# One pass of a two-layer hybrid attention and retention trunk on eight cores: the last block's retention state as one accumulated product, and its last two weight chunks in other buffers

## The chip, the cores and the metric

The kernel runs on one Trainium2 chip with 8 NeuronCores. Each core has TensorE (PE; its weight loads are PEld), VectorE (DVE), ScalarE (ACT), GpSimd (POOL) and SyncE (SP, which issues the DMAs here). The metric is the device time in microseconds of the slowest core, as a median of runs; lower is better.

## What is computed

Two layers run on a prompt of 1024 tokens and on a stream of 64 tokens. A layer projects the normed hidden rows with one weight, does top-256 sparse attention and retention beside each other, and adds two gated terms:

```
u = rms_norm(h) @ w_in        # a_q, a_k, a_v, a_gate, i_q, i_k, i_w, r_q, r_k, r_v, r_gate
score = sum over 8 heads of relu(i_q . i_k) * i_w;  idx = top 256 of score
attn  = softmax(q . k[idx]) @ v[idx]
ret, r = retention(r_q, r_k, r_v)        # o = (q k^T * decay) v + decayed q . r_prev
                                         # r = g^64 * r + sum_j decay(j) k_j v_j^T, chunk by chunk
h = h + [attn * silu(a_gate), ret * silu(r_gate)] @ w_out
h = h + sigmoid(rms_norm(h) @ ple_gate) * (p @ ple_proj)
```

The outputs are the hidden rows and, per layer, the keys, values, indexer keys and the final retention state r.

## The kernel before

The prompt is cut into 8 tiles of 128 rows. The first layer runs for all tiles of a core; in the second layer a core finishes only its own 64-row blocks (`ROLES`). Cores 3 and 0 own one block of the last tile each, and need keys, values and the retention state of all 8 tiles; cores 1 and 4 own one tile with 7 and 6 tiles ahead of it. These four run the branch `if solo:` (the block from L1258 on) as their last block; it is the one place that the change touches.

In it an order is written out by hand: the list `order` holds steps such as ("PJ", name, quarter), and each engine walks the same list and does its part of each step in that order. Every engine's queue is in order, so an instruction that waits holds up all that stands behind it.

- **Weights.** A chunk is 1024 x 512 of a weight, loaded as 8 pieces of 128 x 512 (`splitter`, L318). A piece n is step ("W", n): SP loads it into one of 5 staging buffers once the piece five before is used up (L364), ACT writes its high half in f16 (L369), then DVE (L376) or POOL (L383 and L385) the low half. POOL takes every second piece, and all pieces from number 44 on (`all_from=6 * KT - 4`). The chunks come in the order 3, 4, 7, 8, PLE, 9, 10, 11, 60 pieces in all; 8 and 9 are the halves of w_out, 10 and 11 those of ple_gate. `weight` and `SLOT_OF` give each chunk one of 5 slots of W16. Chunk 10 takes the slot of chunk 5 (the weight of all `rk`), chunk 11 that of chunk 6 (all `rv`), so ACT waits with their first pieces (`slot_user`, `piece`) until the last tile's rk and rv are done.
- **Projections.** ("PJ", name, q) is a quarter of one product on PE (L1877 for rk and rv of a tile, 6 matmuls of 512 columns; L418 for the own rows' ag, rq, rg, 12 matmuls of 256). An atom is one quarter with what follows it; there are 73. After rk of tile i comes DEC: DVE scales it by the decay (L1770), POOL rotates it in five operations (L1644 to L1649). After rv comes RVC: ACT copies it to SBUF. Then U: PE forms the outer product of the tile (L1957, f32), and ST: DVE adds it to the state (L1780) and multiplies the state by the decay of a tile (L1782).
- **Search.** 31 ROUND steps find the 256th largest score by bits: ACT counts signs (L1565), DVE moves the bound with two small operations. They are spread over the first 50 atoms, and the steps of the selection SEL on DVE (L1240 to L1254) over atoms 51 to 58.
- **Attention.** QK, EXP, P and V steps for four heads, with the rest of the atoms between them: the last projections, INNER (q against k of the last tile, L1965), O (its product with v, and q with the state, L1977 and L1978), then M1, MTR, OUT.
- **Norm of O and tail.** O's squares go to DVE for a sum, POOL makes the root in two operations (L1672, L1674: step MSS), DVE scales with it (L1801, step M1). U of the last tile uses the bank that O was in, so it waits for M1. MTR transposes, OUT multiplies by w_out (L418), NORM needs one more POOL operation (L1678), then GATE multiplies by chunks 10 and 11.

## Time and profile before

| | us |
|---|---|
| median of 3 runs | 1046.68 (1044.51 to 1047.86) |
| the profiled execution | 1046.28 |
| its span on core 3, the slowest | 1042.6 |
| its span on core 0 | 1034.2 |
| last block on core 3 | from 859.5 |

The busy shares on core 3 are PE 87%, DVE 68%, ACT 51%, POOL 40%. They are means over the whole program; the last block is read by itself below. Lines with L are those of the kernel before.

### The profile page before, as it was taken

The page shows a single profiled execution, that of the slowest core. Times are in us where ns is not written, and L with a number is a line of the kernel's source. Part 1 is how long each engine was busy: PE and PEld are TensorE (multiplying, and loading weights), DVE is VectorE, ACT ScalarE, POOL GpSimd, SP SyncE. Part 2 cuts the span into 40 slices and gives each one's busy share as a digit, 9 for nine tenths or more (in the row PEclk, how much of TensorE's full clock was granted, in tenths as well). Part 3 has the DMA queues.
Part 4 walks back from the last instruction along what each step waited for, and adds up shares of the span by engine and source line. Part 5 has one row for each costly group of instructions (what it writes and reads, how often), then busy time and mean ns, then how long its engine had stood idle before and what let it go on. Part 6 is the DMA issues. An engine that isn't in the chain of part 4 may idle for free. (4 is left out here: it accounts for less than half of the span.)

```text
span 1042.6 us, 16480 instructions; the slowest of 8 cores (40.2 to 1042.6 us)
## 1 busy us (share of the span) xinstructions
PE 903.0 (87%) x5902; PEld 514.1 (49%) x5902; DVE 707.6 (68%) x1458; ACT 531.5 (51%) x1019; POOL 413.2 (40%) x571
## 2 busy tenths in 40 slices
PE   1868986999899999996999998989899978889655
PEld 1543432444355555554666665644455554444344
DVE  2783886677798787874788898652556665667731
ACT  4654782896133343323676666541443444877251
POOL 1670001452344444430533342210433445788583
PEclk9999998999999999995899999999999999999888
DMA  6432211342100000203332333222733313333131
GB/s 217 142 98 65 71 31 60 112 152 71 41 11 21 11 22 11 61 1 111 122 108 83 123 125 107 87 81 81 250 125 119 114 44 96 119 120 104 61 112 34
DMA packets 54290, 91.86 MB, mean 88 GB/s; under 512 B 9520, under 2 KB 20016, under 8 KB 54192
## 3 DMA queue, kind: packets, MB, share of 16 engines
q1 hardware_dynamic: 53776, 90.55, 27.1%
q8 instruction: 52, 0.85, 0.3%
q14 instruction: 46, 0.38, 0.1%
q10 hardware_dynamic: 416, 0.09, 0.0%
HBM read 74.02 MB, written 16.52 MB: 87 GB/s over the span
## 5 line engine op out<-in xcount | busy, mean ns | idle before, releaser
L397 PE MATMUL PS<-W,H 128*128 128x512 f16 (+1 forms) x2256 | 499.0, 377 | 19.0 <-DVE U L2408 9.6
L397 PEld LDWEIGHTS PS<-W,H 128*128 128x128 f16 x2256 | 219.1, 99 | 255.9 <-DVE U L2408 11.4
L369 ACT ACTIVATE W<-U,cols 128x512 f16<-128x512 f32 (+1 forms) x168 | 114.4, 708 | 28.6 <-DMA U<-w_chunks 23.9
L383 POOL TENSOR_SCALAR U<-U,cols 128x512 f32<-128x512 f32 (+1 forms) x84 | 72.4, 862 | 108.3 <-ACT W L369 106.5
L385 POOL TENSOR_TENSOR W<-U,W 128x512 f16<-128x512 f32 x88 | 110.4, 1255 | 7.3
L1216 DVE TENSOR_SCALAR_CACHE_REDUCE KIT<-SC,cand,rank 128x384 bf16<-128x384 f32 (+1 forms) x124 | 107.8, 869 | 3.1
L1877 PE MATMUL PS<-W,H 128*128 128x512 f16 x384 | 87.1, 382 | 1.7 <-PEq L855 1.7
L376 DVE SCALAR_TENSOR_TENSOR W<-U,cols,W 128x512 f16<-128x512 f32 (+1 forms) x88 | 75.9, 879 | 16.5 <-ACT W L369 16.0
L3126 ACT ACTIVATE U<-PS 128x512 f16<-128x512 f32 (+3 forms) x96 | 46.1, 486 | 49.1 <-PE PS L3296 48.9
L1143 ACT ACTIVATE KIT<-SC,st 128x896 bf16<-128x896 f32 (+3 forms) x62 | 67.5, 1090 | 5.5 <-POOL st L1154 3.5
L3247 DVE SCALAR_TENSOR_TENSOR U<-PS,U 128x512 f16<-128x512 f32 (+3 forms) x96 | 52.7, 552 | 25.0 <-ACT U L3126 24.6
L1877 PEld LDWEIGHTS PS<-W,H 128*128 128x128 f16 x384 | 37.6, 99 | 47.5 <-issue 5.4
L2603 POOL TENSOR_TENSOR U<-U,cosT 128x1024 f32<-128x1024 f32 x8 | 18.8, 2354 | 89.4 <-DVE U L2649 89.4
L3089 ACT ACTIVATE KIT<-KIT,st 128x128 f32<-128x128 f32 (+7 forms) x64 | 49.3, 771 | 6.9 <-DVE st L3178 6.7
L3170 DVE CUSTOM_DVE_ANT_0 KIT<-PS,SC 128x128 f32<-128x128 f32 (+7 forms) x64 | 47.9, 748 | 5.6 <-PE PS L3285 5.4
L3296 PE MATMUL PS<-ident,KIT 128*128 128x128 f32 x288 | 50.1, 284 | 1.5 <-ACT KIT L3089 1.5
L3285 PE MATMUL PS<-KP,U 128*128 128x512 f16 (+3 forms) x192 | 46.1, 354 | 6.0 <-DVE st L3170 4.0
L2384 POOL TENSOR_SCALAR st<-st 128x8 f32<-128x8 f32 x8 | 1.6, 198 | 118.1 <-DVE st L2404 118.1
L2564 ACT ACTIVATE U<-PS 128x512 f32<-128x512 f32 x8 | 4.8, 597 | 84.1 <-PE PS L397 84.1
L449 DVE SCALAR_TENSOR_TENSOR H<-PS,H 128x512 f16<-128x512 f32 x64 | 42.2, 684 | 7.5 <-ACT H L443 7.3
L3312 PEld LDWEIGHTS PS<-V,U 128*128 128x128 f16 x864 | 38.6, 99 | 12.1 <-DVE U L3247 4.0
L3312 PE MATMUL PS<-V,U 128*128 128x64 f16 x864 | 41.8, 195 | 2.8 <-DVE U L3247 2.8
(301 smaller groups left out, 1472.5 us busy)
## 6 DMA issues: line engine op xcount, KB each, us to landing
U<-w_chunks SPq DMA_DIRECT2D x176, 256.0 KB, 3.1
U<-x_prompt SPq DMA_DIRECT2D x16, 512.0 KB, 4.7
p_spill<-U SPq DMA_DIRECT2D x8, 512.0 KB, 4.8
h_spill<-U SPq DMA_DIRECT2D x8, 512.0 KB, 2.9
U<-h_spill SPq DMA_DIRECT2D x8, 512.0 KB, 4.4
KIT<-p_spill SPq DMA_DIRECT2D x8, 512.0 KB, 5.7
U<-w_kvi SPq DMA_DIRECT2D x16, 164.0 KB, 4.0
q_spill<-U SPq DMA_DIRECT2D x8, 256.0 KB, 3.3
```

Source lines behind the costliest of these rows:

```text
L369: nc.scalar.activation(hi, stage, ACT.Copy, scale=gain).then_inc(S("whi"), 1)
L376: nc.vector.scalar_tensor_tensor(lo, stage, gain, hi, ALU.mult, ALU.subtract).then_inc(S("wlo"), 1)
L383: nc.gpsimd.tensor_scalar(stage, stage, gain, 0.0, ALU.mult, ALU.add).then_inc(S("wscaled"), 1)
L385: nc.gpsimd.tensor_tensor(lo, stage, hi, ALU.subtract).then_inc(S("wlo_pool"), 1)
L397: last = nc.tensor.matmul(b.ap[0:r, 0:w], H16[:, x, k, here], slot[:, y, k, 0:w], start=k == 0 and x + y == 0, stop=k == KT - 1 and x == 1)
L1143: nc.scalar.activation(SIGNS[:, 0:length(t)], source(k), ACT.Sign, bias=bound(k), accum_out=tally(k)).then_inc(S("tally"), 1)
L1216: nc.vector.tensor_scalar(MARKS[:, 0:length(t)], tile_scores(j), cand[:, j:j + 1].bitcast(f32), rank[:, j:j + 1], ALU.is_ge, ALU.add, accu ...
L1877: last = nc.tensor.matmul(b.ap, H16[:, x, k, here], slot[:, y, k, :], start=starts and k == ks[0] and x + y == 0, stop=stops and k == ks[- ...
L3089: nc.scalar.activation(lg, lg, ACT.Exp, bias=NM[:, g % 4:g % 4 + 1], accum_out=DEN[:, 8 * (i % 2) + h:8 * (i % 2) + h + 1]).then_inc(S("pr ...
L3247: nc.vector.scalar_tensor_tensor(lo, src, P_SCALE, hi, ALU.mult, ALU.subtract).then_inc(b.freed, 1)
L3296: last = nc.tensor.transpose(b.ap[0:k, j * P:j * P + P], logits(g)[:, kt * P:kt * P + k], ident[:])
L3312: last = nc.tensor.matmul(o.ap[:, out], PT[m % 3][0:k, 512 * x + j * P:512 * x + j * P + P], V16[0:k, kt, y, at], start=kt == 0 and x + y ...
```

## The change

The tiles before the last no longer update the state on DVE. Their k is scaled by a power of the decay instead (`growth`, seven small POOL operations ahead of the list), their outer products add up in one PSUM bank, and DVE copies the sum once. The order of the tiles becomes 0 to 5, 7, 6 on a core with 8 tiles: the last tile's rk and rv come before those of the last but one. rg moves from the end to behind tile 3. Chunk 10 goes into the place of the hidden rows of tiles 0 to 3 in H16, which only rk and rv of these tiles read, chunk 11 into the slot of rg's weight. The 60 pieces are spread evenly over the first 68 of now 74 atoms, and POOL takes every second one throughout. INNER moves to the ring of transposes.

```diff
+SLOT_OF_SOLO = [SLOT_OF[0], [None, 2, 0, 1, 2, 3, 4, 0, 1, 2, None, 0]]
...
+            if slot is None and c == 10:
+                return H16[:, :, :, 0:512]
...
-                load_piece, high, low, low_pool, split_to, n_pieces = splitter(layer, later_loads, stages, shared_from=0, every=2, all_from=6 * KT - 4)
+                load_piece, high, low, low_pool, split_to, n_pieces = splitter(layer, later_loads, stages, shared_from=0, every=2)
...
-                slot_user = {7: "aq", 8: "ag", 9: "rq", 10: f"rk{last_tile}", 11: f"rv{last_tile}"}
+                slot_user = {7: "aq", 8: "ag", 9: "rq", 10: "rv3", 11: "rg"}
...
-                for i in range(1, n_all):
-                    names += [f"rk{i}", f"rv{i}"] + {1: ["ag"], 2: ["rq"], last_tile: ["rg"]}.get(i, [])
+                tile_order = [*range(last_tile - 1), last_tile, last_tile - 1]
+                newest = tile_order[-1]
+                for i in tile_order[1:]:
+                    names += [f"rk{i}", f"rv{i}"] + {1: ["ag"], 2: ["rq"], 3: ["rg"]}.get(i, [])
...
                         if i < last_tile:
-                            after(2, ("U", i))
-                            after(3, ("ST", i))
+                            after(2 if i < newest else 1, ("U", i))
+                            if i == newest:
+                                after(1, ("ST", i))
+                                after(2, ("XIN",), ("PIN",))
...
-                OWN_DONE = max(CHOSEN, next(n for n, steps in enumerate(atoms) if ("PJ", f"rv{last_tile}", 3) in steps) + 1)
+                PACE = len(atoms) - 6
...
-                        if used_atoms <= CHOSEN:
-                            pieces_to(IH + (ready_at[9] - IH) * used_atoms // CHOSEN)
-                        elif used_atoms > OWN_DONE:
-                            pieces_to(ready_at[9] + (n_pieces - ready_at[9]) * (used_atoms - OWN_DONE) // (len(atoms) - KEPT - OWN_DONE))
+                        pieces_to(IH + (n_pieces - IH) * used_atoms // PACE)
...
+                        for n, i in enumerate(range(last_tile - 1, -1, -1)):
+                            newer = decay[:, 4:8] if n == 0 else growth(i + 1)
+                            if n:
+                                pool.wait_ge(B("powers"), n)
+                            nc.gpsimd.tensor_tensor(growth(i), newer, decay[:, 8:12], ALU.mult).then_inc(B("powers"), 1)
...
-                        nc.vector.memset(ST[:], 0.0).then_inc(B("state"), 1)
...
+                                if i < last_tile:
+                                    dve.wait_ge(B("outer"), len(outers))
+                                    nc.vector.tensor_copy(state, sum_bank).then_inc(B("state"), 1)
+                                    continue
...
+                                out = b.ap if final else sum_bank
                                 for h in range(RH):
                                     hs = slice(h * RD, h * RD + RD)
-                                    last = nc.tensor.matmul(b.ap[:, hs], XR[i % 2][:, 512 + h * RD:512 + h * RD + RD], RVB[i % 2][:, hs], start=True, stop=True)
-                                last.then_inc(b.filled, 1)
+                                    last = nc.tensor.matmul(out[:, hs], XR[i % 2][:, 512 + h * RD:512 + h * RD + RD], RVB[i % 2][:, hs],
+                                                            start=final or i == 0 and h == 0, stop=final or i == newest, skip_group_check=not final)
+                                last.then_inc(*((b.filled, 1) if final else (B("outer"), 1)))
```

How the order moves, at three places of core 3's last block. Line numbers grow: L383 and L385 become L388 and L390, L1877 becomes L1893, L1957 becomes L1976, L376 becomes L381.

POOL, around the root of O's norm (L1672 and L1674 before, L1685 and L1687 now); L383 with L385 is one weight piece, L1649 (now L1657) the end of a rotation. Before:

```order
L383 TENSOR_SCALAR U<-U,cols 128x512
L385 TENSOR_TENSOR W_3<-U,W_3 128x512
L1672 TENSOR_SCALAR st<-st 128x2
L1674 TENSOR_TENSOR st<-st,half 128x2
L383 TENSOR_SCALAR U<-U,cols 128x512
L385 TENSOR_TENSOR W_3<-U,W_3 128x512
L383 TENSOR_SCALAR U<-U,cols 128x512
L385 TENSOR_TENSOR W_3<-U,W_3 128x512
```

Now:

```order
L1657 TENSOR_TENSOR U<-U 128x4x64
L388 TENSOR_SCALAR U<-U,cols 128x512
L390 TENSOR_TENSOR W_3<-U,W_3 128x512
L388 TENSOR_SCALAR U<-U,cols 128x512
L390 TENSOR_TENSOR W_3<-U,W_3 128x512
L388 TENSOR_SCALAR U<-U,cols 128x512
L390 TENSOR_TENSOR W_3<-U,W_3 128x512
L1685 TENSOR_SCALAR st<-st 128x2
L1687 TENSOR_TENSOR st<-st,half 128x2
L1691 TENSOR_TENSOR st<-st,half 128x1
```

Before, eight pieces stand ahead of the root since the last rotation, and eight behind it, ahead of L1678. Now three stand ahead, and none behind: the last row, L1691, is the one operation of NORM.

PE, from INNER to the first of O's matmuls; L2031 transposes probabilities, L2039 multiplies them by v, L418 is rg before, L1893 is rv of the last but one tile now. Before:

```order
L1965 MATMUL PS<-U 128x64 x4
L2031 MATMUL PS<-ident,KIT 128x128 x4
L2039 MATMUL PS<-V_3,SC 128x64 x12
L418 MATMUL PS<-W_3,H_3 64x256 x12
L2031 MATMUL PS<-ident,KIT 128x128 x4
L2039 MATMUL PS<-V_3,SC 128x64 x12
L1977 MATMUL PS<-U 64x128
L1978 MATMUL PS<-ST,U 64x128
```

Now (L2051, L2059, L1997 and L1998 are L2031, L2039, L1977 and L1978):

```order
L1893 MATMUL PS<-W_3,H_3 128x512 x6
L2051 MATMUL PS<-ident,KIT 128x128 x4
L2059 MATMUL PS<-V_3,SC 128x64 x12
L1893 MATMUL PS<-W_3,H_3 128x512 x12
L2051 MATMUL PS<-ident,KIT 128x128 x4
L2059 MATMUL PS<-V_3,SC 128x64 x12
L1976 MATMUL PS<-U 128x128 x4
L2051 MATMUL PS<-ident,KIT 128x128 x4
L2059 MATMUL PS<-V_3,SC 128x64 x12
L1997 MATMUL PS<-U 64x128
L1998 MATMUL PS<-ST,U 64x128
```

The four quarters ahead of O are now those of rv, and one outer product (L1976) stands between them and O.

DVE, from the selection's scan to the first head's logits (L1816, now L1832). Before:

```order
L1248 SCALAR_TENSOR_TENSOR KIT<-KIT 128x1024
L1250 SCALAR_TENSOR_TENSOR KIT<-KIT,lost 128x1024
L1780 TENSOR_TENSOR ST<-ST,PS 128x512
L1782 TENSOR_TENSOR ST<-ST,decay 128x512
L1252 SCALAR_TENSOR_TENSOR SC<-SC,thr,KIT 128x1024
L1770 TENSOR_TENSOR U<-PS,decay 128x512
L376 SCALAR_TENSOR_TENSOR W_3<-U,cols,W_3 128x512
L1254 TENSOR_SCALAR SC<-SC 128x1024
L1816 ISA KIT,st<-PS,SC 128x1024
```

Now:

```order
L1253 SCALAR_TENSOR_TENSOR KIT<-KIT 128x1024
L1255 SCALAR_TENSOR_TENSOR KIT<-KIT,lost 128x1024
L1257 SCALAR_TENSOR_TENSOR SC<-SC,thr,KIT 128x1024
L381 SCALAR_TENSOR_TENSOR H_3<-U,cols,H_3 128x512
L1259 TENSOR_SCALAR SC<-SC 128x1024
L1832 ISA KIT,st<-PS,SC 128x1024
```

The state's addition and multiplication (L1780, L1782) and a DEC (L1770) are gone from here; that DEC now stands earlier in the selection, ahead of these rows.

## Rows read from the trace of the kernel before

**Rows 1.** The cores: span and mean granted clock of TensorE.

```profile
core 0: 1034.2 us, clock 0.961
...
core 3: 1042.6 us, clock 0.960
```

**Rows 2.** The chain that ended last: start, length, engine, tile, line; before POOL's run, and after it.

```profile
992.54 0.72 ACT W L369
...
1025.68 0.53 POOLq L1472
```

**Rows 3.** Groups by line, POOL, 992 to 1026 us: busy us, mean ns, idle before.

```profile
L385 POOL TENSOR_TENSOR W<-U,W 128x512 f16<-128x512 f32 x16 | 18.5, 1158 | 1.3
L383 POOL TENSOR_SCALAR U<-U,cols 128x512 f32<-128x512 f32 x16 | 11.7, 732 | 13.5 <-ACT W L369 13.5
L1674 POOL TENSOR_TENSOR st<-st,half 128x2 f32<-128x2 f32 x1 | 0.7, 704 | 0.1
...
L1672 POOL TENSOR_SCALAR st<-st 128x2 f32<-128x2 f32 x1 | 0.2, 191 | 0.1
```

**Rows 4.** Timeline of PE: O's first matmuls, last tile's U, first OUT.

```profile
1000.27 0.45 PE L1977 MATMUL PS<-U 128*64 128x128 f32 x4 [0.29 <-DVE U L1794]
...
1010.36 2.05 PE L1957 MATMUL PS<-U 128*128 128x128 f32 x8 [8.51 <-DVE U L1801]
...
1014.57 4.05 PE L418 MATMUL PS<-W,H 128*64 128x256 f16 x36 [1.04 <-DVE H L431]
```

**Rows 5.** Timeline of DVE: first head's logits, M1, NORM's sum and scaling.

```profile
977.16 1.22 DVE L1816 CUSTOM_DVE_ANT_0 KIT<-PS,SC 128x1024 f32<-128x1024 f32 x1
...
1009.78 0.42 DVE L1801 TENSOR_TENSOR U<-PS,st 128x256 f32<-128x256 f32 x1 [4.73 <-POOL st L1674]
...
1024.70 0.16 DVE L1844 TENSOR_SCALAR st<-PS 128x1 f32<-128x1 f32 x1 [1.01 <-PE PS L1938]
1026.23 0.62 DVE L1849 TENSOR_SCALAR U<-U,st 128x256 f32<-128x256 f32 x2 [1.38 <-POOL st L1678]
```

**Rows 6.** Stretches: length, busy PE, PEld, DVE, ACT, POOL, granted clock, DMA share, GB/s.

```profile
888.00:921.00 33.00, 28.35 (x205) 15.51 (x203) 19.77 (x47) 27.79 (x48) 26.03 (x29) 1.00 0.39 124
921.00:960.40 39.40, 37.53 (x186) 18.64 (x187) 25.96 (x55) 30.45 (x53) 31.89 (x33) 1.00 0.35 110
977.20:1000.30 23.10, 19.54 (x196) 13.08 (x197) 10.76 (x21) 13.85 (x25) 9.22 (x12) 0.89 0.11 36
992.00:1026.00 34.00, 22.33 (x285) 18.61 (x284) 10.73 (x21) 15.87 (x31) 31.14 (x35) 0.80 0.33 101
```

**Rows 7.** Groups by line, ACT, 888 to 960.4 us: the commonest high half.

```profile
L369 ACT ACTIVATE W<-U,cols 128x512 f16<-128x512 f32 x19 | 13.5, 710 | 3.9 <-DMA U<-w_chunks 3.9
```

**Rows 8.** Groups by line, POOL, 888 to 960.4 us: the commonest low half.

```profile
L385 POOL TENSOR_TENSOR W<-U,W 128x512 f16<-128x512 f32 x13 | 16.7, 1288 | 1.1
...
L383 POOL TENSOR_SCALAR U<-U,cols 128x512 f32<-128x512 f32 x10 | 7.8, 785 | 1.0 <-ACT W L369 1.0
```

**Rows 9.** Groups by line, DVE, 888 to 960.4 us: low half, state times decay, state plus product.

```profile
L376 DVE SCALAR_TENSOR_TENSOR W<-U,cols,W 128x512 f16<-128x512 f32 x11 | 11.9, 1086 | 5.9 <-ACT W L369 5.6
...
L1782 DVE TENSOR_TENSOR ST<-ST,decay 128x512 f32<-128x512 f32 x6 | 5.4, 900 | 0.2
...
L1780 DVE TENSOR_TENSOR ST<-ST,PS 128x512 f32<-128x512 f32 x6 | 4.1, 678 | 0.0
```

**Rows 10.** Timeline of PE: U of tile 1, eight quarters, a U, one rg quarter.

```profile
895.34 1.16 PE L1957 MATMUL PS<-U 128*128 128x128 f32 x8 [1.45 <-POOL U L1649]
...
954.54 10.52 PE L1877 MATMUL PS<-W,H 128*128 128x512 f16 x48
964.90 1.05 PE L1957 MATMUL PS<-U 128*128 128x128 f32 x8
...
990.57 0.85 PE L418 MATMUL PS<-W,H 128*64 128x256 f16 x12
```

**Rows 11.** Timeline of POOL in the selection: a piece's first operation.

```profile
966.47 3.17 POOL L383 TENSOR_SCALAR U<-U,cols 128x512 f32<-128x512 f32 x1
```

More of the change, by code:

```diff
@@ L145, in build @@
         sets = [{name: sem(f"{which}_{name}") for name in common + own_names} for which, own_names in zip("abc", names)]
+        sets[1]["outer"], sets[1]["powers"] = sets[1]["state_in"], sets[1]["ready"]
         q_spill = nc.dram_tensor("q_spill", (TILES, P, 8 * P), mybir.dt.float16, kind="Internal").ap()
@@ L263, in numbers @@
         def numbers(which):
-            found = sorted(x.num for x in sets[which].values())
+            found = sorted({x.num for x in sets[which].values()})
             assert found == list(range(found[0], found[-1] + 1))
@@ L290, in weight @@
         def weight(layer, c):
-            slot = (SLOT_OF_SAMPLE if sampled else SLOT_OF)[layer + c // CHUNKS][c % CHUNKS]
+            alone = not sampled and len(own_last) == 1
+            slot = (SLOT_OF_SAMPLE if sampled else SLOT_OF_SOLO if alone else SLOT_OF)[layer + c // CHUNKS][c % CHUNKS]
+            if slot is None and c == 10:
+                return H16[:, :, :, 0:512]
             if slot is None:
@@ L1359, in program @@
                         if i < last_tile:
-                            after(2, ("U", i))
-                            after(3, ("ST", i))
-                        else:
-                            after(1, ("TK",), ("TKC",))
-                            after(2, ("XIN",), ("PIN",))
-                            after(3, ("INNER",))
-                            after(4, ("INB",))
+                            after(2 if i < newest else 1, ("U", i))
+                            if i == newest:
+                                after(1, ("ST", i))
+                                after(2, ("XIN",), ("PIN",))
+                        else:
+                            after(2, ("TK",), ("TKC",))
+                            after(4, ("INNER",))
+                            after(5, ("INB",))
                     elif name == "ag":
@@ L1376, in program @@
                         after(1, ("RGM",))
+                own_atoms = [[("OUT", j, e)] for e in range(2) for j in range(2)]
+                atom(("SPARE",))
                 atom(("O",), ("OSQ",), ("MSS",))
@@ L1379, in program @@
                 atom(("ST", last_tile), ("MTR",), ("MTRC",))
-                for e in range(2):
-                    for j in range(2):
-                        atom(("OUT", j, e))
+                for steps in own_atoms:
+                    atom(*steps)
                 assert not following
@@ L1444, in program @@
                 rP = Ring(bank[6:7], sems_c[5:6])
-                use, decays = {"iq": rA.next(), "aq": rA.next()}, {}
+                use, decays, outers = {"iq": rA.next(), "aq": rA.next()}, {}, {}
+                growth = lambda i: U[:, 10504 + RH * i:10504 + RH * i + RH]
+                sum_bank = bank[7]
                 for what in order:
@@ L1453, in program @@
                         use[what[:2]] = rA.next()
-                    elif kind in ("IQT", "QT", "TQ", "TK", "P", "MTR", "MT", "T"):
+                    elif kind in ("IQT", "QT", "TQ", "TK", "INNER", "P", "MTR", "MT", "T"):
                         use[what] = rT.next()
@@ L1461, in program @@
                         use[what] = rQ.next()
-                    elif kind in ("U", "INNER", "O"):
+                    elif kind == "O" or what == ("U", last_tile):
                         use[what] = rU.next()
+                    elif kind == "U":
+                        outers[what[1]] = len(outers) + 1
                     elif kind == "DEC":
@@ L1498, in _ @@
                             elif what == ("ST", last_tile):
-                                sp.wait_ge(B("state"), n_all + 1)
+                                sp.wait_ge(B("state"), 2)
                                 sp.dma_start(O["new_state_ret_prompt"][layer, 0].rearrange("h d e -> d h e"), ST[:]).then_inc(s_state_out, 16)
@@ L1571, in _ @@
                                 if i >= 2:
-                                    v = use["U", i - 2]
-                                    act.wait_ge(v.filled, v.n + 1)
+                                    act.wait_ge(B("outer"), outers[i - 2])
                                 nc.scalar.activation(RVB[i % 2], w.ap, ACT.Copy, scale=UNIT).then_inc(w.freed, 1)
@@ L1764, in _ @@
                                 i = what[1]
-                                x0, factors, w = (512, decay[:, 4:8], use[f"rk{i}"]) if i != "q" else (0, decay_own.rearrange("p (g y) -> p g y", y=2)[:, :, 0] if halved else decay[:, 0:4], use["rq"])
+                                x0, factors, w = (512, decay[:, 4:8] if i == last_tile else growth(i), use[f"rk{i}"]) if i != "q" else (0, decay_own.rearrange("p (g y) -> p g y", y=2)[:, :, 0] if halved else decay[:, 0:4], use["rq"])
                                 n = factors.shape[-1]
                                 dve.wait_ge(w.filled, w.n + 1)
+                                if i == 0:
+                                    dve.wait_ge(B("powers"), last_tile)
                                 if decays[i]:
@@ L1969, in _ @@
                                 pe.wait_ge(w.freed, w.n + 1)
-                                pe.wait_ge(B("state"), n_all)
+                                pe.wait_ge(B("state"), 1)
                                 w = use[f"rv{last_tile}"]
```

16 lines of the change are left out of this document (7 added, 9 removed).

## The prediction

> **What bounds the kernel now.** I read the cores first, then the chain that ended last, then the groups and the timeline of each engine where that chain runs, and last the busy times by stretch.
>
> The cores: core 3 sets the time, core 0 runs the same program 8.4 us ahead of it [rows 1]. The branch that changes is the last block of both, so both move alike and core 3 stays the slowest. The profiled execution took 1046.28 us, 3.7 more than core 3's span, and stands 0.4 below the median of the runs, 1046.68. The sum is made against 1046.28; two times within 0.3%, about 3.1 us, can't be told apart by a measurement of this kernel.
>
> The chain: from 992.54, when ACT writes the first high half of chunk 10, to 1025.68 it is POOL almost alone [rows 2]. In that stretch POOL works off 16 weight pieces, each a scaling of 0.73 and a subtraction of 1.16, after 13.5 us of waiting for ACT [rows 3]. ACT could not begin because chunk 10 goes into the slot that rk's weight held until the last tile. So work that could lie beside the search is stacked behind it, and two small steps stand in POOL's queue among the pieces. The root of O's norm (0.20 and 0.70) stands behind the eighth: M1 waits 4.73 us for it at 1009.78, and PE waits 8.51 us for M1 before the last tile's U [rows 3, 4, 5]. NORM's root stands behind the sixteenth, until 1025.68.
>
> The stretches: in the search (888 to 960.4, 72.4 us) PE is busy 65.9, ACT 58.2, POOL 57.9 and DVE 45.7 us [rows 6]. PE leads, but with no wide margin, and the change puts more work beside it. In POOL's run (992 to 1026) PE has 22.3 busy us in 34, at a mean granted clock of 0.80 [rows 6].
>
> **The change part by part.** Five terms, each against the profiled execution.
>
> 1. The search, up to its last round. By the even spread 46 instead of 39 pieces are in the list after atom 50, and 8 are there when it begins: 38 in place of 31, 7 more. ACT: 7 high halves by 0.71 [rows 7] are 5.0, so 63.2 busy. POOL has 19 in place of 16: 3 by 0.79 + 1.29 [rows 8] are 6.2, so 64.1. DVE has 19 in place of 15: 4 by 1.09 are 4.4, and it loses six pairs of state work, 0.68 + 0.90 each, 9.5 [rows 9]: 5.1 less. PE: four quarters of rg stand here in place of four of rk or rv. Eight of the latter take 10.52, one is 1.31; one of rg is 0.85 [rows 10]; 1.8 less, 64.1. So three engines stand at 63 to 64 of 72.4 us where one stood at 66, and each waits for the others in a fixed order. I take **0**. The ends: PE's 1.8 earlier, and the wait of 1.45 before the U of tile 1 [rows 10] gone, since DVE has no state work ahead of that tile's DEC: -3.2. Or all 7 high halves lie between rounds, which are a chain of ACT and DVE: +5.0.
>
> 2. The selection. DVE is alone on the path from the last round to the first logits at 977.16. One pair of state work, 0.68 + 0.90 by the means of the search [rows 9], stood in it and is gone: **-1.6**. The three low halves in it stay three. The DEC stays one, only earlier. If these two operations ran in a wait for something else, the term is 0.
>
> 3. From the first logits to M1. Before: 1009.78 - 977.16 = 32.6, of which 23.1 up to O at 1000.27 [rows 4, 5]. Now rv's four quarters stand ahead of O where rg's did, 4 by 1.31 - 0.85, 1.8; and a U of 1.05 [rows 10]. DVE's copy of the sum takes about as long as its addition from the same bank, 0.68, and lies beside the two steps of transposes and values that stand between U and O. O comes at 26.0. Then O itself, four groups of four matmuls that overlap, of which the first takes 0.45 [rows 4]: between 0.9 and 1.8, 1.1 taken as an estimate. Then a square and a sum of 0.42 each, as M1 of the same width, and POOL's 0.90, with four hand-overs of 0.1: M1 at 29.2, **-3.4**. Is POOL free? The rotation of the last but one tile starts when its rk is done. Between that and O stand four quarters, a U, INNER and ten steps of transposes and values, half of what PE does here or more, so rk is done at some 13 (an estimate). A rotation is under 5 us (57.9 less 16 pieces of 2.08, over five and a part, rows 6 and 8) and three pieces of 1.9 [rows 3] follow: POOL is free at 24, before O. The ends: PE stood idle 3.6 of the 23.1 [rows 6], and if the 2.9 of new work fits there it is -6.3; if the last piece, whose low half stands on DVE ahead of M1, is late by the time of one piece on POOL, 1.9, it is -1.5.
>
> 4. U and OUT after M1. U took 2.05 after the idle 8.51 and takes 1.05 to 1.16 elsewhere; 36 matmuls of OUT took 4.05, where three times rg's 12 would take 2.6 [rows 4, 10]. By these U ran at the lower level of the clock, 1.2 GHz against 2.4, and OUT for most of its length. Now PE idles some 2 us before U: from 27.6, O and half a us of V behind 26.0, to 29.6, M1's first operation. After 1.45 the granted clock was still full [rows 10]; after 8.51 it was not. If it stays full, U gives 0.9 and OUT up to half of its time, 2.0; if not, nothing. I take half: **-1.5**.
>
> 5. NORM. Its root waited for the sixteenth piece until 1025.68; what it needs was ready at 1024.86 [rows 5], and with a hand-over it could have begun 0.7 earlier. No piece stands there now: **-0.7**. If DVE's scaling at 1026.23 [rows 5] has another wait behind it, 0.
>
> Costed at nothing: the seven power operations, since POOL has nothing else to do in the block until DVE's first sum (uncovered, 7 by 0.20 [rows 3], 1.4, ahead of DVE's first DEC); the memset of the state; GATE from H16 in place of W16, the same matmuls with another row stride; the loads, the same 60, now beside the search; SP's read of the hidden rows, behind all loads as the output needs it only at OUT's end.
>
> The sum: 0 - 1.6 - 3.4 - 1.5 - 0.7 = -7.2, and 1046.28 - 7.2 = **1039.1 us**.
>
> On term 1 a row and a rule are weighed. In the selection, with DVE busy nearly throughout, a piece's scaling on POOL took 3.17 where the tail shows 0.73 [rows 3, 11]; in the search the mean is 0.79, so I keep 2.08 for a piece.
> The Trainium skill, "SBUF — State Buffer", section "Who interferes with whom", says that GpSimd and a DVE instruction with two SBUF inputs share a port that one of them holds for its whole length while the other stands. By that rule the four added low halves would block POOL for 4.4 us more and the six state multiplications that go would free 5.4, so POOL would come out 1 us shorter and the sum at -8.2 at best.
>
> **The rivals.**
>
> - The search gives the gain back (0.17). All 7 high halves lie in the chain of rounds, +5.0, and the last load delays M1, -1.5 in term 3: 5.0 - 1.6 - 1.5 - 1.5 - 0.7 = -0.3, 1046.0; with one of the two alone 1041 to 1044. For it: ACT's rounds leave short gaps, and it waits for loads in the search already. Against: before, 31 high halves already stood beside 31 rounds, and PE, not ACT, had the most work [rows 6].
> - POOL becomes the bound of the search, and it is slower (0.08). The place is 888 to 960.4, the mechanism the one of rows 11. Besides pieces POOL has 57.9 - 16 x 2.08 = 24.6 there. With 19 pieces of c each it needs 24.6 + 19c; it is slower than before by over 3.1 once that is over 72.4 + 7.2 + 3.1, c = 3.06. Half-way between 2.08 and the 3.17 + 1.29 of the piece in rows 11, at 3.27, it needs 86.7, 14.3 more, less 7.2: 1053.4. For it: U waits for POOL's rotations in the search [rows 10]. Against: the mean is 2.08, and DVE has 5.1 us less to do there.
> - Everything falls out well (0.14): -3.2 - 1.6 - 3.4 - 2.9 - 0.7 = -11.8, 1034.5. For it: full clock after 1.45; against: three engines near 64 of 72.4.
> - That the change doesn't do what it says is excluded by the order: three pieces ahead of the root where eight stood, none ahead of NORM's.
>
> **How the numbers follow.** The forecast, -4 to -10, has 0.61. Faster by over 0.3%: forecast and the good case, 0.75. Within: the first rival, 0.17. Slower: POOL's rival, 0.08. The range leaves out POOL's rival, the end of the first rival above 1045, and what lies below 1034: 1034 to 1045.
>
> **What would show it.** POOL idle before the root of O's norm, and no wait of DVE for it over 1 us; the wait of PE before the last U near 2 and not 8.5; the first logits within 5 us of 977; O about 26 after them; U near 1.1; the last high half well ahead of GATE. It is wrong if the last round comes over 5 us later, with ACT waiting for loads or PE for rotations, or if M1 waits for the last piece.

## The result and the profile after

The changed kernel takes 1038.82 us (median of 9 runs, 1036.10 to 1126.97) where the kernel before takes 1045.09 beside it (9 runs, 1042.32 to 1048.12). The ratio is 0.9931 with a 95% interval of 0.9911 to 0.9951. Executions like that of 1126.97, in which one die shows a lower clock, count in the median times and are left out of the ratios and of all else. The forecast was 1039.1, faster, and the range 1034 to 1045 holds the result. But the last block gave only 3.3 to 4.2 us of the 7.2 that were forecast, so the time and the block have to be told apart.

The cores of the profiled execution of 1038.82 us, to be read against [rows 1]:

```profile
core 0: 1037.1 us, clock 0.955
...
core 3: 1033.4 us, clock 0.963
```

Core 3 is 9.2 us shorter than in [rows 1], core 0 is 2.9 longer. Much of that is not the change: the work before the last block is the same, and a core enters that block, at its first product of rk, at another time in every execution. Core 3 entered at 859.5 before and at 854.8 after, 4.7 us earlier, core 0 at 850.6 and 856.8. So everything below is read from the entry. The table gives each stage as "core 3 / core 0" in us, each bound being the start of the first row of a step in the timelines of PE and DVE: the end of the search is FOUND, then the logits of the first head, O, M1, the first matmuls of OUT, and NORM's scaling. The second execution of each of the two kernels comes from the experiments.

| kernel | entry to FOUND | to logits | to O | to M1 | to OUT | to NORM | block in all |
|---|---|---|---|---|---|---|---|
| before, 1st | 100.9 / 99.9 | 16.7 / 16.7 | 23.1 / 23.7 | 9.5 / 9.4 | 4.8 / 4.8 | 11.7 / 12.6 | 183.0 / 183.6 |
| before, 2nd | 99.1 / 99.8 | 16.7 / 16.7 | 23.2 / 23.8 | 9.4 / 9.4 | 4.8 / 4.8 | 11.7 / 12.7 | 181.2 / 183.7 |
| after, 1st | 103.5 / 104.2 | 15.2 / 16.2 | 26.1 / 25.7 | 3.1 / 3.1 | 3.8 / 4.2 | 10.7 / 10.4 | 178.6 / 180.3 |
| after, 2nd | 103.5 / 104.2 | 15.2 / 16.2 | 26.2 / 25.6 | 3.1 / 3.1 | 3.7 / 4.2 | 10.7 / 10.4 | 178.8 / 180.3 |

By the means of two executions the block is 3.4 us shorter on both cores, where the sum of the terms was 7.2.

The entry is not yet a good mark for the search. On core 3 the kernel before reached the first ROUND step on ACT 28.4 us after its entry in one execution and 26.8 in the other, with the same program. In both PE waits 2.73 us ahead of transposes (L1891), and the four f32 products that sum up the scores follow (L1932). Behind that wait the clock fell in the first execution and not in the second, here as stretches of 4 us (length, busy PE, PEld, DVE, ACT, POOL, granted clock, DMA share, GB/s), first and second:

```profile
875.50:879.50 4.00, 3.45 (x8) 1.35 (x9) 1.63 (x2) 0.00 (x0) 3.84 (x6) 0.62 0.01 4
```

```profile
874.50:878.50 4.00, 3.53 (x16) 1.66 (x17) 1.55 (x2) 1.32 (x2) 3.84 (x6) 1.00 0.02 4
```

The four products took 3.58 and 1.94 us, so 1.6 us of scatter lie ahead of the first round, which comes 26.2 to 28.4 us after the entry in all runs here. Counted from the first round, the search takes (core 3 / core 0) 72.5 / 72.0 and 72.3 / 72.0 before, and 75.2 / 76.4 and 75.0 / 76.3 after: 2.7 and 4.3 us longer. From there to its end the block is 4.2 us shorter on core 3 and 3.3 on core 0.

Core 3, timeline of PE behind the attention (start, length, engine, line, operation, and the idle time before it with what ended it), against [rows 4]:

```profile
999.56 0.45 PE L1997 MATMUL PS<-U 128*64 128x128 f32 x4 [0.64 <-DVE SC L1839]
...
1000.61 0.52 PE L2059 MATMUL PS<-V,SC 128*128 128x64 f16 x12
1003.23 1.14 PE L1976 MATMUL PS<-U 128*128 128x128 f32 x8 [2.09 <-DVE U L1817]
...
1006.42 4.05 PE L423 MATMUL PS<-W,H 128*64 128x256 f16 x36 [0.93 <-DVE H L436]
```

Timelines of DVE and of POOL there, against [rows 3, 5]:

```profile
1001.13 0.42 DVE L1813 TENSOR_REDUCE st<-U 128x2 f32<-128x256 f32 x1 [1.07 <-ACT U L1603]
...
1001.94 0.75 DVE L381 SCALAR_TENSOR_TENSOR W<-U,cols,W 128x512 f16<-128x512 f32 x1 [0.19 <-ACT W L374]
1002.65 0.42 DVE L1817 TENSOR_TENSOR U<-PS,st 128x256 f32<-128x256 f32 x1
...
1017.15 0.62 DVE L1865 TENSOR_SCALAR U<-U,st 128x256 f32<-128x256 f32 x2 [0.68 <-POOL st L1691]
```

```profile
999.45 1.16 POOL L390 TENSOR_TENSOR W<-U,W 128x512 f16<-128x512 f32 x1
1001.64 0.19 POOL L1685 TENSOR_SCALAR st<-st 128x2 f32<-128x2 f32 x1 [1.04 <-DVE st L1813]
1001.92 0.70 POOL L1687 TENSOR_TENSOR st<-st,half 128x2 f32<-128x2 f32 x1
```

POOL is done with its last piece before the sum of squares comes, and stands idle 1.04 us for it; its root ends at 1002.62, and M1 begins at 1002.65. DVE does the last low half in that time, so that neither waits for the other. U waits 2.09 us where it waited 8.51. But OUT's 36 still take 4.05 us.

The search, whose term was 0, became longer. PE there on core 3, with the waits for POOL's rotations, then the whole search and two of the stretches of 4 us that follow such a wait:

```profile
908.50 1.98 PE L1976 MATMUL PS<-U 128*128 128x128 f32 x8 [2.70 <-POOL U L1657]
...
928.78 1.79 PE L1976 MATMUL PS<-U 128*128 128x128 f32 x8 [2.89 <-POOL U L1657]
```

```profile
883.30:958.30 75.00, 66.43 (x412) 36.48 (x411) 38.75 (x94) 62.17 (x108) 62.42 (x67) 0.95 0.41 127
...
908.00:912.00 4.00, 3.50 (x24) 3.03 (x26) 2.36 (x5) 3.12 (x6) 3.83 (x5) 0.58 0.12 26
...
928.00:932.00 4.00, 3.22 (x24) 2.75 (x26) 1.75 (x6) 4.00 (x8) 3.83 (x5) 0.64 0.06 15
```

Before, the search was granted full clock throughout [rows 6]; now U waits 2.70 and 2.89 us, and the mean clock of the stretches behind is 0.58 and 0.64.

### The profile page after: what moved, and what is told of

It is laid out like the page before. It is cut to its first block and busy times, and to the rows that moved or that the text cites. A ratio compares the mean times of both kernels' runs of the same rounds, so it can differ in the third digit from the quotient of the medians.

```text
span 1037.1 us, 16450 instructions; the slowest of 8 cores (39.9 to 1037.1 us)
## 1 busy us (share of the span) xinstructions
PE 908.4 (88%) x5902; PEld 516.6 (50%) x5902; DVE 700.0 (67%) x1451; ACT 531.6 (51%) x1019; POOL 399.7 (39%) x562
## 5 line engine op out<-in xcount | busy, mean ns | idle before, releaser
L374 ACT ACTIVATE W<-U,cols 128x512 f16<-128x512 f32 (+1 forms) x160 | 108.6, 708 | 16.1 <-DMA U<-w_chunks 12.1
L388 POOL TENSOR_SCALAR U<-U,cols 128x512 f32<-128x512 f32 (+1 forms) x76 | 64.5, 849 | 98.8 <-ACT W L374 96.3
L390 POOL TENSOR_TENSOR W<-U,W 128x512 f16<-128x512 f32 x76 | 95.1, 1251 | 6.3
L1893 PE MATMUL PS<-W,H 128*128 128x512 f16 x384 | 88.3, 385 | 3.5 <-DVE U L1802 1.8
L381 DVE SCALAR_TENSOR_TENSOR W<-U,cols,W 128x512 f16<-128x512 f32 (+1 forms) x92 | 75.3, 835 | 22.0 <-ACT W L374 21.4
L1893 PEld LDWEIGHTS PS<-W,H 128*128 128x128 f16 x384 | 37.4, 99 | 49.9 <-issue 6.8
```

The costliest lines, as they stand in the source:

```text
L374: nc.scalar.activation(hi, stage, ACT.Copy, scale=gain).then_inc(S("whi"), 1)
L381: nc.vector.scalar_tensor_tensor(lo, stage, gain, hi, ALU.mult, ALU.subtract).then_inc(S("wlo"), 1)
L388: nc.gpsimd.tensor_scalar(stage, stage, gain, 0.0, ALU.mult, ALU.add).then_inc(S("wscaled"), 1)
L390: nc.gpsimd.tensor_tensor(lo, stage, hi, ALU.subtract).then_inc(S("wlo_pool"), 1)
L1893: last = nc.tensor.matmul(b.ap, H16[:, x, k, here], slot[:, y, k, :], start=starts and k == ks[0] and x + y == 0, stop=stops and k == ks[- ...
```

## The experiments

Ratios are to the kernel before, run on the same chip. The stages are those of the table above, core 3 / core 0; "search" is from its first round to FOUND, and FOUND and block count from the entry, with the scatter told above.

| run | median us | ratio, interval | FOUND | search | logits to M1 | M1 to NORM | block |
|---|---|---|---|---|---|---|---|
| weights alone | 1042.11 | 0.9994 [0.9966, 1.0022] | 104.4 / 108.4 | 77.6 / 82.2 | 26.2 / 27.4 | 14.5 / 16.0 | 181.2 / 189.4 |
| state alone | 1039.95 | 0.9951 [0.9923, 0.9980] | 99.6 / 98.2 | 71.3 / 72.0 | 33.2 / 33.1 | 16.5 / 16.5 | 180.7 / 179.5 |
| old pace in the search | 1041.97 | 0.9961 [0.9928, 0.9995] | 97.3 / 97.0 | 70.5 / 70.7 | 36.0 / 37.3 | 13.3 / 15.4 | 177.6 / 181.0 |
| filler ahead of U | 1036.48 | 0.9930 [0.9892, 0.9969] | 103.6 / 104.1 | 75.2 / 77.9 | 29.4 / 29.1 | 12.2 / 12.2 | 177.9 / 177.8 |
| after again | 1036.89 | 0.9933 [0.9913, 0.9954] | 103.5 / 104.2 | 75.0 / 76.3 | 29.3 / 28.7 | 14.4 / 14.6 | 178.8 / 180.3 |
| other tail order | 1033.52 | 0.9899 [0.9878, 0.9920] | 102.1 / 105.9 | 75.3 / 78.1 | 28.8 / 28.3 | 12.4 / 10.9 | 176.2 / 178.1 |
| tail order and filler | 1034.62 | 0.9917 [0.9896, 0.9938] | 102.3 / 102.4 | 75.6 / 76.2 | 28.5 / 28.4 | 10.9 / 10.9 | 174.7 / 174.8 |
| every third on POOL | 1037.38 | 0.9945 [0.9926, 0.9965] | 102.1 / 104.6 | 74.6 / 77.3 | 27.6 / 28.1 | 13.3 / 14.6 | 175.6 / 180.3 |
| U later | 1039.45 | 0.9931 [0.9904, 0.9958] | 103.4 / 105.0 | 74.9 / 76.9 | 29.4 / 28.3 | 14.3 / 13.2 | 178.8 / 179.5 |
| U later, tail order, filler | 1035.47 | 0.9902 [0.9876, 0.9928] | 101.5 / 104.9 | 74.7 / 77.1 | 28.8 / 28.7 | 10.9 / 10.9 | 174.4 / 177.5 |
| short high halves | 1038.82 | 0.9942 [0.9920, 0.9963] | 102.7 / 105.9 | 74.4 / 78.1 | 28.7 / 28.9 | 14.6 / 14.6 | 179.5 / 182.8 |

**Both kernels again.** The changed kernel beside others on one chip, unchanged; and the kernel before, one execution.

> The changed kernel once more, beside the others on one chip. Theory: block time of cores 0 and 3 (first product of the last block to the end) 178 to 181 us, 3 to 5 less than in the kernel before, and 0.6 to 0.8% faster in all. Rival (part of the gain lay in when the block was entered in that one execution): block time as said but the time only 0.3 to 0.4% faster.

> The kernel before once more, for a second execution of its last block. Theory (the block runs alike in every execution, and only the time at which a core enters it differs): block time 183 to 184 us on cores 0 and 3, the last round at 99.9 and 100.9 us after entry, first logits to M1 32.6 to 33.1, all within 0.7 us of the first execution. Rival (the block itself varies as much as the spans do): some of these differ by over 1.5 us.

The ratio came again, 0.9933, and so did the changed kernel's stages, within 0.2 us. The kernel before came within 0.7 us of its first execution but for FOUND on core 3, 99.1 in place of 100.9. On that point the rival holds; 1.6 of the 1.8 us are the fall of the clock ahead of the first round. In the same runs the median of the longer of the two spans went from 1039.9 to 1034.8, 5.1 us, and the device time beyond that span from 3.7 to 1.6, 2.1 us. The block explains 3.3 to 4.2 of the 5.1, as counted from the first round. The rest lies within the scatter of the entry, and the 2.1 has no step of the block behind it.

**The weights' part alone**, with the state still updated by DVE tile by tile:

```diff
-                    names += ... last_tile: ["rg"]}.get(i, [])
+                    names += ... 3: ["rg"]}.get(i, [])
...
+                for _ in range(4):
+                    atom(("SPARE",))
                 atom(("O",), ("OSQ",), ("MSS",))
```

> The kernel before with the weights' part of the change alone: chunk 10 in the hidden rows, chunk 11 in rg's slot, rg after tile 3, even pieces, every second on POOL; the state is still updated tile by tile, and four empty atoms stand where rg stood. Read on cores 0 and 3 from the first product of the last block. Theory (the 7 more pieces lengthen the search through ACT's high halves and the loads, and the late gain comes from the cleared POOL queue): the last round at 103 to 106 us after entry (100 to 101 in the kernel before, 103.5 to 104.2 in the changed kernel), selection 16 to 17, first logits to M1 28 to 30 in place of 32.6, time 1040 to 1043. Rival (the new state steps lengthen the search): the last round at 100 to 102, and the time at 1038 to 1040 already.

**The state's part alone**, with slots, pace, rg and POOL's last 16 pieces as before:

```diff
...
-                slot_user = {7: "aq", 8: "ag", 9: "rq", 10: "rv3", 11: "rg"}
+                slot_user = {7: "aq", 8: "ag", 9: "rq", 10: f"rk{last_tile - 1}", 11: f"rv{last_tile - 1}"}
...
```

> The changed kernel with the weights' part undone: chunks 10 and 11 in the slots that rk and rv held, rg last, the old pace of pieces with the last 16 on POOL; the outer products still add up in one bank. Theory: the last round at 98 to 101 us after entry, since DVE has 9.5 us less and no piece is added; selection 15 to 16; M1 still waits 3 to 6 us for POOL's pieces; time 1042 to 1045. Rival (the state's part lengthens the search, or brings the late gain): the last round at 103 or later, or M1's wait under 2 us and the time under 1041.

The theory held on which part does what. With the weights alone the search on core 3 takes 77.6, 5.2 longer than before, and the tail's gain is there: logits to M1 26.2, under the 28 to 30 expected, since four empty atoms stand where the changed kernel has the products of rv. The two cancel, and its time can't be told from the kernel before. Core 0 of that execution can't be compared: its granted clock was 0.81, apart from falls, from 939 to the end. With the state alone the search is as long as before or 1.1 shorter, and M1 still waits 4.71 us for the root behind POOL's pieces; POOL itself has waited 12.8 us for ACT. DVE there, then POOL's waits:

```profile
1002.69 0.42 DVE L1817 TENSOR_TENSOR U<-PS,st 128x256 f32<-128x256 f32 x1 [4.71 <-POOL st L1687]
```

```profile
POOL U L386 <- ACT W L372: 12.8, 1, 12.8
```

Its time, 1039.95, came out better than the 1042 to 1045 that I expected; beyond the longest span it has 1.8 us (median) where the kernel before has 3.6 in the same runs, which no step of the block explains. The two parts need each other: with the weights alone the selection on core 3 takes 19.3 us, beyond the 16 to 17 expected, with DVE's state steps and the new pieces both in it.

**The old pace in the search**: 44 pieces up to the end of the selection, the other 16 behind it.

```diff
-                        pieces_to(IH + (n_pieces - IH) * used_atoms // PACE)
+                        if used_atoms <= CHOSEN:
+                            pieces_to(IH + (ready_at[9] - IH) * used_atoms // CHOSEN)
+                        else:
+                            pieces_to(ready_at[9] + (n_pieces - ready_at[9]) * (used_atoms - CHOSEN) // (PACE - CHOSEN))
```

> The changed kernel with the pace of before up to the end of the selection (44 pieces by then, 39 after atom 50), the other 16 spread evenly over the ten atoms behind it. Theory (pieces in the search cost it 2.6 to 4.3 us): the last round at 100 to 101.5 us after entry in place of 103.5 to 104.2, first logits to M1 between 29 and 31, time 1035 to 1038. Rival one (the search is longer because of the state's part): the last round stays at 103 or later and the time at 1038 to 1041. Rival two (the 16 pieces only move the loss): the last round comes earlier, but first logits to M1 grows to 32 and the time stays at 1038 to 1040.

The second rival it is, and further than it said: first logits to M1 grows to 36.0 and 37.3, not 32, and the time is above its 1038 to 1040. Without the 7 pieces the search, from its first round, takes 70.5 and 70.7 in place of 75.1 and 76.3, so they cost 4.6 and 5.6 us, 0.7 to 0.8 us each, near the 0.71 of a high half. FOUND moves by 6.2 and 7.2, but 1.6 of that lies ahead of the first round. The attention takes it all back: logits to O takes 31.9 and 32.8 in place of 26.1 and 25.7. There ACT stands 4.7 us for loads, the copy of the last rv stands behind that, and PE waits 2.85 us for it. ACT's waits between 971 and 1003, and PE's row:

```profile
ACT W L374 <- DMA U<-w_chunks: 4.7, 2, 4.0
```

```profile
999.56 1.23 PE L1979 MATMUL PS<-U 128*128 128x128 f32 x8 [2.85 <-ACT U L1585]
```

So the pieces cost at least as much in the attention as in the search, and the pace is not the lever.

**A filler ahead of the last tile's U**: 24 matmuls into the bank that OUT overwrites.

```diff
+                                if final and halved:
+                                    v = use["OUT", 0]
+                                    free(v)
+                                    weights_of(9)
+                                    for z in range(2):
+                                        last = own_product(layer, v, t, 9, range(4 * z, 4 * z + 2), True, True)
```

> The changed kernel with 24 matmuls on old data (two quarters of an own product, some 1.7 us) put into PE's wait of 2.1 us ahead of the last tile's U; their result is overwritten. Theory (the wait ahead of U lowers the granted clock, and the clock costs OUT its 4.05 for 36 matmuls): OUT's 36 at full clock, 2.0 to 2.6 us, and a time 1 to 2 us under the changed kernel's, 1036.5 to 1038. Rival (the clock follows an idle before, or the shorter wait of 0.9 us ahead of OUT): OUT stays near 4.05 and the time at 1038 to 1040.

Core 3, timeline of PE and the stretches of it:

```profile
1003.99 1.50 PE L423 MATMUL PS<-W,H 128*64 128x256 f16 x24
1006.06 1.16 PE L1982 MATMUL PS<-U 128*128 128x128 f32 x8 [0.57 <-DVE U L1817]
...
1009.16 2.16 PE L423 MATMUL PS<-W,H 128*64 128x256 f16 x36 [1.34 <-DVE H L436]
```

```profile
1006.00:1009.00 3.00, 1.76 (x22) 1.51 (x22) 2.04 (x5) 0.38 (x1) 0.00 (x0) 1.00 0.02 5
1009.00:1011.40 2.40, 2.24 (x37) 2.04 (x38) 1.04 (x4) 0.00 (x0) 0.00 (x0) 1.00 0.38 109
```

PE now idles 0.57 us ahead of U. The clock stays at 1.00, though PE idles another 1.34 ahead of OUT, and OUT's 36 take 2.16 on both cores. M1 to NORM falls from 14.5 to 12.2. So the wait ahead of U is what lowered the clock that OUT ran at, and it cost 2.2 us. The time's ratio is too wide to show 2 us by itself; the stages show it. Over all runs, the ten cores that wait 2.09 or 2.10 us ahead of U all show the fall, but where it lands differs: OUT takes 3.69 to 4.05 on eight of them, and 2.16 and 2.15 on core 3 of the run with every third piece on POOL and core 0 of the run with U later, where U took the fall instead. PE on the first of these:

```profile
1003.87 2.05 PE L1976 MATMUL PS<-U 128*128 128x128 f32 x8 [2.10 <-DVE U L1817]
...
1007.97 2.16 PE L423 MATMUL PS<-W,H 128*64 128x256 f16 x36 [0.93 <-DVE H L436]
```

**Another order behind O**: the values of the last heads in PE's wait, the transposes of M1 ahead of U, DVE's last state step behind the attention's hidden rows; then the same with 12 filling matmuls ahead of the transposes.

```diff
-                order += [("MTC",)]
+                order += [("MTC",), ("ST", last_tile)]
+                if halved:
+                    order.remove(("ST", last_tile))
+                    for step, ahead_of in ((("V", 2, 1), ("XIN",)), (("U", last_tile), ("OUT", 0, 0))):
+                        order.remove(step)
+                        order.insert(order.index(ahead_of), step)
+                else:
+                    order.pop()
```

> The changed kernel with the steps behind O in another order on the cores that hold half a tile: the values of the last heads fill PE's wait for M1, the transposes of M1 stand ahead of the last tile's U, and DVE does the last state step behind the hidden rows of the attention. Theory (the path from M1 to OUT goes through U 1.1 us and a value step 0.8 us): M1 to OUT 2.4 to 2.8 us in place of 3.8; PE still idles about 1.5 us ahead of M1's transposes, and the clock at OUT stays at half or rises with an even chance: time 1 to 3 us under the changed kernel's. Rival: DVE's hidden rows of the attention become late, OUT's second part waits, and the time stays within 1 us.

> The order behind O as in the run with another tail order, and 12 matmuls on old data (0.85 us) ahead of PE's wait for M1's transposes; their result is overwritten. Theory: OUT's 36 at full clock (2.2 us) and M1 to OUT 2.4 to 2.8 us, so 3 to 4 us under the changed kernel's time and 1 to 1.5 under that with the filler alone. Rival: what comes behind OUT (the hidden rows of the attention) is not ready earlier, so M1 to NORM stays at 12.2 as with the filler alone.

With both, PE behind O on core 3:

```profile
1002.79 1.22 PE L2071 MATMUL PS<-V,SC 128*128 128x64 f16 x36
1003.95 0.85 PE L423 MATMUL PS<-W,H 128*64 128x256 f16 x12
1005.78 0.44 PE L1908 MATMUL PS<-ident,U 128*128 128x128 f32 x2 [0.98 <-DVE U L1826]
1006.05 1.06 PE L1983 MATMUL PS<-U 128*128 128x128 f32 x8
1007.15 2.16 PE L423 MATMUL PS<-W,H 128*64 128x256 f16 x36
```

U now fills the time in which ACT and DVE write the hidden rows, OUT follows it without a gap and at full clock, and M1 to OUT is 2.3. The order alone left core 0 at full clock (OUT 2.16) and core 3 half-way (2.84), behind a wait of 1.76 us on both; M1 to OUT is 2.3 and 3.1 there, where 2.4 to 2.8 had been expected. With the filler both are full. From the first round to the end the block takes 147.9 and 148.6, 2.4 and 3.8 under the changed kernel; counted from the entry it is 4.1 and 5.5, of which 1.7 lie ahead of the first round. Beside the changed kernel on the same chip the medians are 1033.52 and 1034.62 against 1036.89, and the intervals of their ratios overlap that of the changed kernel. So with the filler the expected 3 to 4 us in the time were not reached, and between the two orders the times don't decide.

**What makes a piece dear in the search.** Three runs took one cost each: POOL's share (every=3 in place of 2), PE's wait ahead of U (two steps later), ACT's high halves (64 of 512 columns for 11 pieces; all_from=99 only marks the block there and moves no piece).

```diff
-        ... splitter(layer, later_loads, stages, shared_from=0, every=2)
+        ... splitter(layer, later_loads, stages, shared_from=0, every=3)
```

> The changed kernel with every third piece on POOL in place of every second (20 of 60 in place of 30; DVE takes 40). Theory (POOL's pieces ahead of its rotations hold PE up in the search, 6.7 us of PE's waits, and DVE has 36 idle us there): the last round at 100.5 to 102.5 us after entry in place of 103.5 to 104.2, the selection 1 us longer, time 0 to 2 us under the changed kernel's. Rival (ACT's high halves between the rounds and the loads are what lengthens it): the last round stays at 103 to 105, the selection grows by 1 to 2, and the time is 1 to 2 us above the changed kernel's.

```diff
-                            after(2 if i < newest else 1, ("U", i))
+                            after(4 if i < newest else 1, ("U", i))
```

> The changed kernel with the outer products of all tiles but the last two issued two steps of PE later (four steps behind the tile's last rv in place of two), so that POOL's rotation is done when PE comes to them. Theory (PE's waits of 2.0 to 2.9 us for rotations that stand behind pieces, and the two falls of the granted clock that follow them, make up a good part of the 2.6 to 4.3 us that the search lost): PE's waits for rotations ahead of U under 3 us in sum in place of 5.8, at most one fall of the clock, the last round at 100.5 to 102.5 us after entry, time 1 to 3 us under the changed kernel's. Rival (the high halves on ACT between the rounds set the pace of the search, and PE's waits lie beside them): the last round stays at 103 to 104.5 and the time within 1 us.

> The later outer products together with the other order behind O and the 12 filling matmuls. Theory (the two act in different stages and add): block time 172 to 174 us on cores 0 and 3, time 1030.5 to 1033, about 1.1% under the kernel before. Rival (they do not add): 1033 to 1035 as without the later outer products.

```diff
+                if all_from is not None and 10 <= n < 46 and n % 7 in (0, 3):
+                    stage, hi = stage[:, 0:64], hi[:, 0:64]
```

> The changed kernel, but for 11 of the 38 pieces that lie in the search (10, 14, 17, 21, 24, 28, 31, 35, 38, 42, 45) ACT writes the high half of the first 64 columns only: this leaves out seven eighths of these high halves, and the weights are wrong there; loads, low halves and all waits stay. It takes 11 by some 0.5 us from ACT, 5.5 us, about what the 7 more pieces brought to ACT. Theory (ACT's high halves in the chain of rounds are the cost of the added pieces): the last round at 98 to 100.5 us after entry in place of 103.5 to 104.2, and 3 to 5 us under the changed kernel's time. Rival one (POOL's rotations behind its pieces set the pace): the last round at 102.5 to 104 and the time within 1.5 us. Rival two (the loads do): ACT's waits for loads grow by what its work shrinks, and the last round stays.

None of the three gives the search back. With every third piece POOL's busy time falls from 62.4 to 52.9, and the search is 0.5 shorter on core 3 and 0.9 longer on core 0. PE's first wait for a rotation ahead of U is 3.03 us on core 3 and 3.02 on core 0, and a second, ahead of the transposes of q, 2.92 and 2.41. Yet core 3 kept full clock and core 0 did not. Core 3: the first wait, and the stretch behind it; core 0: the stretch behind it there; then the whole search of core 3 and of core 0:

```profile
909.15 1.16 PE L1976 MATMUL PS<-U 128*128 128x128 f32 x8 [3.03 <-POOL U L1657]
```

```profile
909.40:913.40 4.00, 4.00 (x40) 2.75 (x40) 1.66 (x5) 2.44 (x5) 3.78 (x4) 1.00 0.30 94
```

```profile
902.20:906.20 4.00, 3.95 (x28) 3.40 (x30) 1.67 (x5) 2.74 (x6) 3.83 (x4) 0.50 0.22 60
```

```profile
885.90:959.50 73.60, 64.50 (x417) 34.23 (x415) 41.98 (x99) 61.06 (x108) 52.94 (x55) 1.00 0.39 126
```

```profile
878.70:954.80 76.10, 69.01 (x417) 36.48 (x416) 41.82 (x98) 60.93 (x108) 52.77 (x55) 0.93 0.39 122
```

The same 417 matmuls are 4.5 us more of PE at a clock of 0.93 than at 1.00: that is the clock's price in PE's busy time. That it also makes the search longer is not shown: with the shorter high halves core 0 has the higher mean clock, 0.98 against 0.95 on core 3, and the longer search, 78.1 against 74.4. With U later the time is that of the changed kernel, the clock falls once in the search of each core and not twice, and the search is no shorter. The wait only moves: PE now stands 4.0 us ahead of the transposes of q, for q's rotation.

```profile
PE PS L1901 <- POOL U L1657: 4.0, 1, 4.0
...
PE PS L1976 <- POOL U L1657: 1.4, 1, 1.4
```

With the shorter high halves ACT is 3.8 us less busy on core 3, and the search is 0.7 shorter there and 1.8 longer on core 0: ACT waits longer for loads, 7.2 us in place of 6.0, and PE still waits 6.2 for rotations ahead of U, at a clock of 0.95.

```profile
887.80:962.00 74.20, 65.30 (x404) 35.62 (x403) 37.48 (x94) 58.33 (x108) 61.38 (x66) 0.95 0.39 128
```

Later outer products on top of the tail order and filler add nothing that can be told, 147.6 and 149.7 from the first round to the end, where 172 to 174 had been expected from the entry and 174.4 and 177.5 came. So my theory of ACT's chain falls. What is shown is that more pieces in the search make it longer, and that relief on one of the three engines gave back at most 0.7 us, on core 3, and nothing on core 0; other waits took its place. Which link of the ring closes it (a load waits for the low half five pieces before, a rotation for a piece, PE for the rotation, DVE's scaling for PE) stays open.

## Why the prediction was right or wrong

- **Term 1, the search, 0.** This is the step that failed. From the first round it was +2.7 on core 3 and +4.3 on core 0, towards the upper end of 5.0. I compared busy sums of 63 to 64 in 72.4 us and took the room for enough. The sums came close: ACT 62.2, POOL 62.4 and PE 66.4, the last one with falls of the clock in it. But engines that wait for each other in a fixed order did not fill the stretch to that share. A gain beside the pieces did come, though not the 3.2 of the lower end: with the pace of before the search is 1.3 to 1.9 us shorter than in the kernel before. The pieces took it back more than twice over, at 0.7 to 0.8 us each, about the 0.71 that the upper end counted. What I missed altogether is the clock in the search, which fell behind waits of 2.7 to 3.0 us ahead of U; that this lengthened the search is not shown.
- **The rule on the shared port** (the Trainium skill, "SBUF — State Buffer", "Who interferes with whom") would have made POOL 1 us shorter than I did. POOL's busy time in the search rose by 4.5 us where I had 6.2. A piece there is 0.76 + 1.26 us where [rows 8] have 0.79 + 1.29, 1.1 us for 19 pieces; one operation of a rotation, 1.4 us, also lies outside the stretch now. The trace leans to the rule, but a shorter POOL did not shorten the search.
- **Term 2, the selection, -1.6.** -1.5 on core 3, and -0.5 on core 0.
- **Term 3, first logits to M1, -3.4.** O came 26.1 after the first logits and M1 29.2, as worked out; POOL was idle ahead of the root. But it was free only at 27.1, not at 24, so the margin was the 1.04 us of its wait. On core 0 the term was -4.4. The last low half on DVE ends as the root does, so it cost nothing.
- **Term 4, the clock of U and OUT, -1.5.** Mis-sized: U gave its 0.9 on core 3 (1.14 in place of 2.05), OUT nothing (4.05). The row of 1.45 that I leaned on was too far from 2.09. With the filler it could be seen that full clock is worth 2.2. And the term held for core 3 alone: on core 0 of the kernel before, OUT already took 2.16 in both executions, behind a wait of 8.4 us and a U of 2.05; in the changed kernel it takes 3.95 and 3.92 there.
- **Term 5, NORM, -0.7.** The wait went from 1.38 to 0.68.
- **The sum.** On core 3 the terms come to +2.7 - 1.5 - 3.4 - 1.0 (M1 to OUT) - 1.0 (OUT to NORM), -4.2 in place of -7.2. The time fell by 6.3 all the same: beside the experiments 2.1 us were saved beyond the spans, and no run shows why. The total was met through an error and a windfall, and I had no step for the latter. That core 3 sets the time was no property of the program either: of the runs of the kernel before beside the experiments, core 3 had the longer span in 45 of 49 on three chips, and in 3 of 14 on a fourth.
- **The first rival** (the search gives the gain back) had the right mechanism for the search and about the right price of a piece, 0.7 to 0.8 us against 0.71; what it left out is the gain of 1.3 to 1.9 beside it, and M1 was not delayed. The second (POOL as the bound) is not what happened: with 9.5 us less on POOL the search was 0.5 shorter on core 3 and 0.9 longer on core 0.

## What to carry to other kernels

Work that moves beside a stretch of coupled engines can cost more than its share of idle time suggests: price it by a run at another pace, not by adding busy times. Where two cores reach a stage at times that scatter by 10 us, compare stages from a common step, check in two executions of one kernel that this step itself holds still, and keep the total apart. A wait of two us on PE ahead of a row of matmuls may cost twice, once as a wait and once in the clock behind it; useful steps and filling ones in that wait both helped here, the filling ones on all cores that had them.

## What had not been expected of the hardware

- The granted clock fell behind PE's waits of 2.09 us (ahead of the last U) and of 2.70 and 2.89 us (in the search), to its lower level, 1.2 GHz against 2.4. Behind the first it was 1.00, then 0.61 and 0.50 in the three microseconds from 1003 on core 3. U itself still ran at full speed there, 1.14, and OUT's 36 behind it did not, 4.05 against 2.16.

```profile
1003.00:1004.00 1.00, 0.77 (x7) 0.81 (x8) 0.51 (x2) 0.00 (x0) 0.00 (x0) 1.00 0.00 0
1004.00:1005.00 1.00, 1.00 (x17) 0.99 (x16) 0.50 (x1) 0.00 (x0) 0.00 (x0) 0.61 0.00 0
1005.00:1006.00 1.00, 0.48 (x3) 0.08 (x1) 0.94 (x3) 0.38 (x1) 0.00 (x0) 0.50 0.00 0
```

- Such a wait did not always lower it. With every third piece on POOL core 3 waited 3.03 and 2.92 us in the search at a clock of 1.00, and core 0 of the same execution fell behind 3.02 and 2.41. With the weights alone core 3 fell behind 1.95 and kept 1.00 behind 2.47. Ahead of the first round a wait of 2.73 lowered it in one execution of the kernel before and not in the other.

- The device time stands 1.6 us above the longest span in the changed kernel (median of 5 runs, 1.4 to 1.8) and 3.7 in the kernel before beside it (11 runs, 1.9 to 4.4). On another chip the kernel before has 2.6 (14 runs). With every third piece on POOL it is 3.5. No run here shows why.
